# Second modulation pair ahead of the first trunk matmuls, and three smaller moves beside it

## What was changed

TensorE takes the second pair (`mod_pair(2)`) before unit 0 rather than between its halves. SyncE issues block 1 (shift low) before the first two weight tiles rather than after them. ScalarE copies the results of blocks 2 and 3 one at a time, between feature tiles 0 to 1, 2 to 3 and 4 to 7. VectorE makes the low half of unit 2's weights before its part of the tables and the convolution's history rather than after them.

```diff
                     sp.dma_start(w_raw[u % 2][:, 0:KT, :], w_ain[:, :, bass.ds(col, 128)]).then_inc(S[f"w_landed{u % 2}"], 16)
+            mod_weights(1)
             mix_in_w(0, True, units=range(2))
-            for q in range(1, 4):
+            for q in range(2, 4):
                 mod_weights(q)
             sp.wait_ge(S["tables_in"], 16 * N_EARLY)
...
             pe.wait_ge(S["rstd_set"], 1)
+            mod_pair(2)
...
                     for u in range(2):
                         unit("mix_in", 0, u, h_hi, h_lo, waits=[("hlo_ready", 2)], tiles=tiles)
-                    if tiles[0] == 0:
-                        mod_pair(2)
                 pe.wait_ge(S["mod_kept"], 4)
...
             sh, s_, _ = site(0)
-            affine(0, s_, sh, tiles=range(4))
-            rows(2, 4)
+            affine(0, s_, sh, tiles=range(2))
+            rows(2, 3)
+            affine(0, s_, sh, tiles=range(2, 4))
+            rows(3, 4)
             affine(0, s_, sh, tiles=range(4, KT))
...
             modulate(0, s_, sh, range(4, KT))
-            for t in (13, 15):
-                table_group(t, later_tiles[t - 12])
-            dve.wait_ge(S["tr_taken_a"], 8)
-            dve.wait_ge(S["tr_taken_v"], 8)
-            history(sca[:, :, :], PTv(R_STA, 128), PTv(R_ACW, 24), KT, ts[:, :, :])
 
             def mix(i, first):
                 for e in range(2):
                     j = 2 * i + e
                     split_lo(6 * i + 3 * e + 2, e % 2, KT)
+                    if first and e == 0:
+                        for t in (13, 15):
+                            table_group(t, later_tiles[t - 12])
+                        dve.wait_ge(S["tr_taken_a"], 8)
+                        dve.wait_ge(S["tr_taken_v"], 8)
+                        history(sca[:, :, :], PTv(R_STA, 128), PTv(R_ACW, 24), KT, ts[:, :, :])
                     dve.wait_ge(S["out_taken"], 6 * i + 3 * e + 2)
```

## What the kernel has to compute

```python
def modulated_norm(x, c, w_mod, b_mod, g):
    shift, scale, gate = jnp.split(c @ w_mod + b_mod, 3, axis=-1)
    h = rmsnorm(x, g) * (1 + scale[:, None, :]) + shift[:, None, :]
    return h, gate[:, None, :]

def short_conv_mixer(h, prev, w_in, conv_w, conv_b, w_out):
    bg, cg, u = jnp.split(h @ w_in, 3, axis=-1)
    y, st = causal_conv(cg * u, prev, conv_w, conv_b)
    return (bg * y) @ w_out, st

# layer 0 of the trunk
h, gate = modulated_norm(x, c, mod_w[0, 0], mod_b[0, 0], norm_g[0, 0])
o, st = short_conv_mixer(h, conv_a_prev[0], a_w_in[0], a_conv_w[0], a_conv_b[0], a_w_out[0])
```

## The kernel as it stood

| | before |
|---|---|
| time, median of 3 runs | 1611.89 us (1608.54 to 1612.63) |
| the profiled execution's own time | 1610.76 us |
| its span | 1609.0 us |
| granted TensorE clock, mean | 0.969 |
| TensorE busy (PE) | 1502.3 us, 93% |
| VectorE busy (DVE) | 787.3 us, 49% |
| ScalarE busy (ACT) | 607.7 us, 38% |
| HBM read | 186.80 MB |

### Profiler output for the unedited kernel

How to read it: one execution, slowest core, us unless ns; L and a number is a source line. 1 busy time by engine, 2 the same in 40 slices (tenths; PEclk the granted TensorE clock), 3 DMA queues, 4 the chain that set the end, 5 groups by cost and what they waited for, 6 DMA issues and landing times. The chain is left out here.

```text
span 1609.0 us, 32428 instructions
## 1 busy us (share of the span) xinstructions
PE 1502.3 (93%) x12210; PEld 1365.1 (85%) x12210; DVE 787.3 (49%) x1465; ACT 607.7 (38%) x1068; POOL 274.4 (17%) x272
## 2 busy tenths in 40 slices
PE   5899997999999999999888999987989999999996
PEld 3699995999999999889757755565949999999995
DVE  3354426566416663352132266756176663266634
ACT  4333334433323333252252366643353332233422
POOL 0011121011001112200003355521211110011120
PEclk7899999999999999989988999998999999999998
DMA  9423357233323333713953214633662333233321
GB/s 334 148 79 100 91 172 256 63 91 91 109 77 89 91 101 108 261 37 98 233 175 66 93 28 137 197 114 90 190 229 79 91 101 96 79 92 91 111 73 59
DMA packets 270455, 193.80 MB, mean 120 GB/s; under 512 B 32811, under 2 KB 236827, under 8 KB 270229
## 3 DMA queue, kind: packets, MB, share of 16 engines
q1 hardware_dynamic: 267357, 184.23, 38.3%
q10 hardware_dynamic: 3016, 8.48, 1.6%
HBM read 186.80 MB, written 10.45 MB: 123 GB/s over the span
## 5 line engine op out<-in xcount | busy, mean ns | idle before, releaser
L816 PE MATMUL pu<-h_hi,w_hi 128*128 128x260 f32 x2240 | 458.9, 286 | 26.1 <-DVE h_lo L1742 19.1
L816 PE MATMUL pu<-h_hi,w_lo 128*128 128x260 f32 x2240 | 455.4, 285 | 0.0
L816 PE MATMUL pu<-h_lo,w_hi 128*128 128x260 f32 x2240 | 455.3, 285 | 0.0
L816 PEld LDWEIGHTS pu<-h_hi,w_hi 128*128 128x128 f32 x2240 | 350.0, 191 | 31.7 <-issue 18.6
L816 PEld LDWEIGHTS pu<-h_hi,w_lo 128*128 128x128 f32 x2240 | 349.6, 191 | 0.0
L816 PEld LDWEIGHTS pu<-h_lo,w_hi 128*128 128x128 f32 x2240 | 349.5, 191 | 0.0
L1768 DVE TENSOR_TENSOR w_lo<-w_raw,w_hi 128x1024 fp32r<-128x1024 f32 (+1 forms) x164 | 215.7, 1315 | 237.6 <-ACT w_hi L1194 210.5
L1194 ACT ACTIVATE w_hi<-w_raw 128x1024 fp32r<-128x1024 f32 (+1 forms) x158 | 176.0, 1117 | 62.5 <-PE pu L816 62.3
L816 PE MATMUL pu<-act_hi,w_hi 128*128 128x260 f32 x832 | 167.9, 283 | 0.1
L816 PE MATMUL pu<-act_hi,w_lo 128*128 128x260 f32 x832 | 167.8, 283 | 0.0
L816 PE MATMUL pu<-act_lo,w_hi 128*128 128x260 f32 x832 | 167.3, 282 | 0.0
(11 more groups left out here) (327 smaller groups left out, 1617.6 us busy)
## 6 DMA issues: line engine op xcount, KB each, us to landing
w_raw<-in_ffn_w_up SPq DMA_DIRECT2D x88, 512.0 KB, 3.8
mw_z<-in_mod_w SPq DMA_DIRECT2D x13, 2048.0 KB, 12.9
w_raw<-in_ffn_w_down SPq DMA_DIRECT2D x32, 704.0 KB, 4.4
w_raw<-in_a_w_in SPq DMA_DIRECT2D x24, 512.0 KB, 3.8
mw_w<-in_mod_w SPq DMA_DIRECT2D x6, 2048.0 KB, 12.4
mw_h<-in_mod_w SPq DMA_DIRECT2D x4, 2048.0 KB, 11.1
w_raw<-in_w_kv SPq DMA_DIRECT2D x12, 512.0 KB, 3.7
w_raw<-in_a_w_out SPq DMA_DIRECT2D x8, 512.0 KB, 3.6
```

Source lines behind the costliest of these rows:

```text
L816: last = mm(pu[slot][:, PSO + HALF * c:PSO + HALF * (c + 1)], w[:, k, :], h[:, k, HALF * c:HALF * (c + 1)], start=(k == 0 and w is w_hi[s] ...
```

## Timing with the edit

Change in run time: -0.72%.

| | before | after |
|---|---|---|
| time, median of 7 runs | 1611.71 us (1608.54 to 1612.66) | 1600.63 us (1596.17 to 1604.10) |
| the profiled execution's own time | 1610.76 us | 1602.06 us |
| its span | 1609.0 us | 1600.2 us |

The ratio is 0.9928, with a 95% interval of 0.9911 to 0.9945: the kernel is 0.7% faster, about 11 us. The seven runs after spread over 8 us and leave a gap: three lie at 1596.2 to 1596.7, four at 1600.6 to 1604.1. The granted TensorE clock, as the mean of each run, goes with them: 0.972 in each of the three, 0.971, 0.970, 0.969 and 0.967 in the four, falling as the time rises. By the span and clock of the two ends, (1 - 0.967) x 1602.3 against (1 - 0.972) x 1594.3, the difference in clock is worth about 8 us, an estimate; that is the whole spread.

What follows compares the result with a forecast made beforehand. TensorE, busy for 93% of the span, was taken as the bound. The third unit's start 5.7 us earlier plus about 1.5 us for fewer slow matmuls gave 7.2 us (0.45%): 1604.5 us, range 1600.5 to 1608.5.

Steps and rivals of the forecast that it cites:

- The trunk's start: At the kernel's start: the fourth block lands at about 37.4, then product and transposes; trunk begins at about 44.6, not 37.5.
- the new transfer order wins nothing more: In the early transfers: first shift block ahead of the weight tiles adds no gain, since the fourth block's landing sets trunk start.
- Unit 2's start: Behind halves and table transposes: without its 3.03 us wait, the third unit begins at 61.6 instead of 67.3, 5.7 us earlier.
- What the slow matmuls cost: After each of the two pauses: fewer slow matmuls, about 1.5 us gained, an estimate.
- the 7.2 us forecast: Over the whole kernel: the total gain predicted, 7.2 us or 0.45%.
- The gain was carried to the end: From 75 us on: TensorE is the bound and carries the gain of 7.2 us to the end.
- The strongest way to the other side: Early transfers share bandwidth differently: fourth block lands 8 us later, at about 45; trunk begins past 52, time about 1613.

## Looking back

### Why the prediction was right in direction and too small

**The main cause** is the removal of two pauses of TensorE at the start: 4.26 us of waiting for `h_lo`, the low part of the normalized rows that VectorE makes, and 3.03 us for `w_lo`, the low half of unit 2's weights. A unit is one weight tile of the mixer's input product; the trunk is the run of their matmuls, and units 0 and 1 take it in two halves of four feature tiles each. The pairs are the modulation blocks: the first pair serves the tiles of the first half, the second those of the second. In the profiled executions unit 2 ended at 74.76 us before and at 66.56 after, 8.2 us earlier. Each stretch of that sum, from the two timelines:

| stretch on TensorE | before, us | after, us | difference |
|---|---|---|---|
| start of the trunk | 37.52 | 44.94 | +7.4 |
| between the halves of units 0 and 1 (second pair, and 4.26 of waiting for `h_lo`) | 9.8 | 0 | -9.8 |
| the matmuls of both halves | 14.9 | 13.9 | -1.0 |
| table transposes | 2.1 | 1.8 | -0.2 |
| unit 2's wait for its low half | 3.0 | 0 | -3.0 |
| unit 2's matmuls | 7.5 | 5.9 | -1.5 |
| end of unit 2 | 74.76 | 66.56 | -8.2 |

So the two waits make 7.3 us of the 8.2, faster matmuls of the units 2.5 and the tables 0.2; against that, the trunk begins 7.4 us later, of which 5.6 is the second pair's own work, no longer between the halves, and 1.9 is lost. The second pair's work did not vanish. It moved to a place where TensorE was waiting for transfers anyway, and while the first half of the trunk runs, VectorE and ScalarE prepare the tiles of the second. With the low half of unit 2 put back behind the tables, and the rest of the change kept, the kernel took 1605.56 us and the wait was back with 3.95 us; its ratio of 0.9956 against 0.9928 is about 4.5 us. Not all of that difference in time arises at the start, but in traces with the clock up ahead of the trunk unit 2 ended at 66.26 and 66.94 with its low half behind the tables, and at 62.37 and 62.38 with it ahead, so about 4 us does. With the second pair's move alone the kernel took 1605.22 us against 1611.75, and TensorE ran from the trunk's first matmul to the tables without a wait.

**The trunk's start: right in the profiled run.** It was forecast at 44.6 and was 44.94. What set it was named rightly, the landing of the fourth modulation block at about 37.4, then its product and the transposes; it landed at 37.9. In four other traces with the second pair first, the block landed at 37.4 to 38.2 and the trunk began at 41.20 to 42.99, as product and transposes ran faster: that the forecast met 44.94 so closely is in part luck. The forecast that the new transfer order wins nothing more held as well: with the old order put back the kernel took 1599.22 us, ratio 0.9929 against 0.9928.

**Unit 2's start: right to 1.0 us.** Forecast at 61.6; it was 60.63, and the 1.0 us of faster matmuls in the halves is the main part of the difference.

**What the slow matmuls cost: too small.** This is the step that failed. The prediction took the rows of the first pair, 3.65 and 3.58 us, as the price of product and transposes ahead of the trunk, and added 1.5 us for slow matmuls in all, a term for which it names no rows. In the kernel before, three stretches of the trunk ran slowly in part: the first half took 7.6 us, the second 7.3 and unit 2 7.5, where each took 5.8 to 5.9 at full pace in the kernel with spare matmuls ahead of the trunk. First, in the profiled run of after, unit 2 alone gave back 1.5 us and the halves 1.0, which makes 2.5 and not 1.5. Second, and more, the prices ahead of the trunk aren't fixed. In that run the granted clock was at its lower level until the trunk was 5 us old. These are the windows of before and after (window, its length, busy us of PE, PEld, DVE, ACT, POOL with counts, granted clock, DMA share, GB/s):

```profile
24.00:41.00 17.00, 10.64 (x47) 7.54 (x48) 6.53 (x16) 5.72 (x9) 0.00 (x0) 0.50 1.07 368
...
37.50:45.00 7.50, 7.48 (x48) 7.38 (x48) 2.46 (x4) 2.39 (x5) 0.00 (x0) 0.77 1.02 340
45.00:55.00 10.00, 5.74 (x51) 3.15 (x49) 4.28 (x13) 4.04 (x7) 0.13 (x2) 0.81 0.68 237
55.00:62.00 7.00, 7.00 (x47) 6.94 (x48) 2.35 (x4) 3.83 (x7) 0.00 (x0) 0.78 0.50 120
...
67.30:75.00 7.70, 7.70 (x52) 7.54 (x56) 3.88 (x7) 0.13 (x1) 1.12 (x1) 0.78 0.47 136
```

```profile
37.50:45.00 7.50, 7.08 (x33) 4.10 (x33) 1.49 (x3) 1.67 (x4) 0.14 (x2) 0.50 1.08 361
45.00:55.00 10.00, 10.00 (x66) 10.00 (x66) 6.42 (x15) 5.13 (x8) 0.00 (x0) 0.74 0.97 309
55.00:62.00 7.00, 7.00 (x61) 6.81 (x60) 3.08 (x10) 4.22 (x12) 0.00 (x0) 1.00 0.24 70
```

Before, TensorE was at the lower level from the first pair on (0.50 from 24 to 41 us) and still in the trunk's first matmuls, and again in and behind the second pause (0.81, then 0.78) and behind the third (0.78). After, there is one slow stretch (0.50, then 0.74), and the clock is 1.00 from there to 75 us. In other runs of the same order on TensorE even this stretch is shorter. With the first shift block's transfer put back behind the weight tiles, the transposes took 1.95 us, the trunk began at 42.99 at full pace, and unit 2 ended at 62.37, 12.4 us earlier than before and not 8.2; there the halves and unit 2 gave back 4.8 us. With spare matmuls in the gaps ahead of the trunk, which compute nothing that is used, it ended at 62.38, and all four runs lay within 1597.07 and 1599.13, while the seven of the changed kernel lie at 1596 to 1604.

So the slow matmuls were worth 2.5 us where the clock came up late and 4.8 us, with an earlier trunk besides, where it came up early; the 7.2 us forecast was short of even the first case by 1.0. Over all runs the granted clock says the same: its mean was 0.9675 in ten runs of the kernel before and 0.9704 in the seven of the changed kernel, at mean spans of 1609.7 and 1597.8 us, so the time lost to the lower clock is about 52 and 47 us. That is 5 us less, an estimate that takes TensorE as busy throughout. The Trainium skill, "TensorE: Matmul & The Clock Gate", Part 1, says that the count of slow matmuls at a kernel's start differs from run to run of the same kernel. The traces here are one of each kernel, so they show it only between kernels with the same order on TensorE: 0 us of slow trunk in one and about 5 us in another.

**The clock alone does not make the gain, though.** With spare matmuls in the three pauses of the kernel before, the matmuls behind the second and third pause ran at full pace, and the time fell by 1.9 us only (0.9990, interval 0.9980 to 1.0000). In its trace the faster matmuls gave back 3.1 us, of which the spare matmuls and a later start took 1.8. The pauses have to go, and the clock is a second gain on top.

**The gain was carried to the end: right.** The end of the mixer came 8.2 us earlier and the profiled span was 8.8 us shorter, with a lead that rose to 10.6 us and fell to 8.4 on the way. The strongest way to the other side, the fourth block landing 8 us later, didn't happen. In the sum itself, 1611.9 less 7.2 is 1604.7 where 1604.5 was forecast, which changes nothing.

**What stays open.** The median gained 11.1 us and the profiled pair 8.7. The clock ahead of the trunk explains up to 4.2 us of difference between runs. The mean clock of the changed kernel's runs on their own (0.972 in the three fastest, 0.967 to 0.971 in the four others) fits that, but doesn't say where in a run it was low, so a run without a trace isn't shown to be the one case or the other. The clock in the later part differs between runs as well: for 780 to 800 us of before it was 0.91, and for the matching window of after 1.00, while at 900 to 920 it was 0.95 and after 0.79. With the low half of unit 2 put back, 2.7 us were lost between 677 and 712 us, far behind any line of the change, at a clock of 0.76 against 0.84; no run shows why. And the two parts alone measured 6.5 us (second pair) and 7.7 us (low half), together more than the 11.6 of the whole change by its ratio, though the intervals are wide enough for the sum; the low half alone was expected at 4.5 and the rest of its gain wasn't found.

### What to carry to other kernels

Where the bounding engine stops in the middle of its main work to make something small and then waits for what others do with it, make the small thing earlier, in time when that engine waits for transfers in any case; a later start that runs through beats an earlier start with pauses. Then look at which of the other engines' queues hold the next unit's input behind work that nobody is waiting for: here making a 1.2 us VectorE operation earlier was worth about 4 us. When you price work at the very start, take its duration at both clock levels and give the range both ends.

### What the runs showed of the hardware that was not expected

The granted clock at the start differed between runs of nearly the same program. The fourth block's product took 3.65 us in the changed kernel, 2.77 with the second pair's move alone, 3.58 with the old transfer order, 1.95 with the low half put back and 1.96 with the gaps filled; the transposes behind it took 3.58 us in the first and 1.95 in the others.

The clock can fall after the pause is over. In the kernel before, unit 2's matmuls began at full pace at 67.29, after 3.03 us of waiting, and slowed only 0.8 us later (start, us):

```profile
67.88 0.40 PE L816 MATMUL pu<-h_hi,w_lo 128*128 128x260 f32 x2
68.12 0.51 PE L816 MATMUL pu<-h_hi,w_hi 128*128 128x260 f32 x2
68.42 0.64 PE L816 MATMUL pu<-h_lo,w_hi 128*128 128x260 f32 x2
...
71.80 0.40 PE L816 MATMUL pu<-h_hi,w_hi 128*128 128x260 f32 x2
```

So a wait of 3.0 us cost another 1.5 us, in matmuls that no row shows as waiting for anything; only the granted clock of the window (0.78) tells it. In the changed kernel TensorE ran the fourth block's product and the transposes one behind the other from 37.92 to 44.94, and the clock stayed at 0.50, 1.2 GHz, all the while. With the second pair's move alone it rose within the same product, which took 2.77 us.
